# Modulation weights of two transformer blocks read in three stages instead of one

**Profiler page.** One profiled execution on the slowest core, in us unless ns is written; L12 is line 12 of the kernel. 1 busy time (PEld: TensorE's weight loads), 2 busy tenths in 40 slices (PEclk: granted clock), 3 DMA queues, 4 the chain that ended last, 5 costly groups with the idle time before them and its releaser, 6 DMA issues. The chain is left out here.

```text
span 4854.2 us, 53847 instructions
## 1 busy us (share of the span) xinstructions
PE 3816.2 (79%) x19314; PEld 3030.3 (62%) x19314; DVE 2686.0 (55%) x2959; ACT 1895.5 (39%) x2139; POOL 829.3 (17%) x716
## 2 busy tenths in 40 slices
PE   4799979348886829999659999898186785999962
PEld 0588846238886627888547777556164674877752
DVE  0321077734334467999743434289744345988855
ACT  0211035344443216777522233241142124777742
POOL 0000020213231201222220000034152002211102
PEclk8799989679998959999879999879598897999986
DMA  8522160251113319999842222232312646999974
GB/s 361 189 87 74 47 220 10 70 161 49 53 54 114 104 62 354 397 392 397 304 141 89 74 79 69 82 132 91 114 50 83 205 91 243 392 392 392 392 273 185
DMA packets 419289, 857.83 MB, mean 177 GB/s; under 512 B 56000, under 2 KB 165505, under 8 KB 412961
## 3 DMA queue, kind: packets, MB, share of 16 engines
q1 hardware_dynamic: 381648, 739.15, 42.7%
q0 software_dynamic: 28432, 98.37, 5.8%
q10 hardware_dynamic: 9024, 17.83, 1.0%
HBM read 708.84 MB, written 141.70 MB: 175 GB/s over the span
## 5 line engine op out<-in xcount | busy, mean ns | idle before, releaser
L1677 DVE TENSOR_TENSOR exp_w_rest<-exp_raw,exp_w_top 128x2048 fp32r<-128x2048 f32 x384 | 871.7, 2289 | 183.2 <-ACT exp_w_top L1583 182.5
L1583 ACT CAST exp_w_top<-exp_raw 128x2048 fp32r<-128x2048 f32 x384 | 733.7, 1915 | 284.8 <-DMA exp_raw<-in_moe_w 99.4
L1483 PE MATMUL exp_up<-exp_w_top,exp_xt_top 128*128 128x512 f32 x1024 | 407.4, 398 | 3.9 <-issue 2.9
L1484 PE MATMUL exp_up<-exp_w_rest,exp_xt_top 128*128 128x512 f32 x1024 | 405.1, 396 | 0.0
L1485 PE MATMUL exp_up<-exp_w_top,exp_xt_rest 128*128 128x512 f32 x1024 | 405.0, 395 | 0.0
L3368 PE MATMUL proj_acc<-proj_h_top,proj_w_top 128*128 128x512 f32 x800 | 321.7, 402 | 5.8 <-PE proj_acc L3370 5.8
L3370 PE MATMUL proj_acc<-proj_h_top,proj_w_rest 128*128 128x512 f32 x800 | 311.6, 390 | 0.0
L3369 PE MATMUL proj_acc<-proj_h_rest,proj_w_top 128*128 128x512 f32 x800 | 311.5, 389 | 0.0
L1483 PEld LDWEIGHTS exp_up<-exp_w_top,exp_xt_top 128*128 128x128 f32 x1024 | 195.0, 190 | 47.9 <-issue 4.9
L1485 PEld LDWEIGHTS exp_up<-exp_w_top,exp_xt_rest 128*128 128x128 f32 x1024 | 194.9, 190 | 43.9
L1484 PEld LDWEIGHTS exp_up<-exp_w_rest,exp_xt_top 128*128 128x128 f32 x1024 | 195.1, 190 | 42.8
(11 more groups left out here) (550 smaller groups left out, 8571.2 us busy)
## 6 DMA issues: line engine op xcount, KB each, us to landing
exp_raw<-in_moe_w SPq DMA_DIRECT2D x192, 1024.0 KB, 13.4
exp_raw<-in_w_gate SPq DMA_DIRECT2D x64, 1024.0 KB, 9.7
exp_raw<-in_w_up SPq DMA_DIRECT2D x64, 1024.0 KB, 8.6
exp_raw<-in_w_down SPq DMA_DIRECT2D x64, 1024.0 KB, 8.9
mod_w<-in_w_mod SPq DMA_DIRECT2D x48, 1024.0 KB, 17.7
proj_raw<-in_w_in SPq DMA_DIRECT2D x39, 1024.0 KB, 5.3
exp2x_raw<-in_moe_w SPq DMA_DIRECT2D x18, 1024.0 KB, 8.6
scratch_rows<-exp_y POOLq DMA_DIRECT2D x32, 512.0 KB
```

Source lines behind the costliest of these rows:

```text
L1483: pe.matmul(out, l_top, w_top[s][:, cs], start=(kk == 0), stop=False)
L1484: pe.matmul(out, l_top, w_rest[s][:, cs], start=False, stop=False)
L1583: act.copy(w_top[slot(at, u, Q)][:, :], raw[slot(at, u, R)][:, :]).then_inc(top_done, 1)
L1677: dve.tensor_tensor(w_rest[s][:, :], raw[slot(at, u, R)][:, :], w_top[s][:, :].bitcast(F32), ALU.subtract).then_inc(rest_done, 1)
```

**Timings so far.**

| what | us |
|---|---|
| median of 3 runs | 4876.85 |
| lowest, highest | 4870.46, 4881.19 |
| the profiled execution's own time | 4855.74 |
| its span in the trace | 4854.2 |
| PE, DVE, ACT, POOL busy in it | 3816.2, 2686.0, 1895.5, 829.3 |
| first load of the stage after `mod` | at 146.17 |
| `conv` stage, first issue to the next stage's first issue | 887.65 to 1019.41 |
| `pick` stage, likewise | 3103.13 to 3479.18 |

**Computes.**

```python
# first block: a second condition, c_ctx, for the 256 context tokens, only sh1c and sc1c used
sh1, sc1, gt1, sh2, sc2, gt2 = split(silu(c) @ w_mod + b_mod, 6)
p = modulate(x, norm1_g, sh1, sc1) @ w_in          # rms_norm * (1 + scale) + shift
q, k, v, qkv, gate, ab = split(p, IN_SPLIT_POINTS)
q, k, v = split(short_conv(qkv, conv_w))           # silu(sum of three shifted products)
q = l2_normalize(q) * GDN_DK ** -0.5; k = l2_normalize(k)
...                                                # attention, delta rule
x = x + gt1 * (... @ w_out)
x = x + gt2 * expert_choice_ffn(modulate(x, norm2_g, sh2, sc2), ...)
# second block, the same form with c_2, w_mod_2, b_mod_2
mod = silu(c) @ w_mod + b_mod
... u = modulate_2(h, norm1_g, sh1, sc1); proj = u @ w_in
... dsa_attention: for each query the 256 keys with the largest index score
... h = h + g1 * mix; u2 = modulate_2(h, norm2_g, sh2, sc2); h = h + g2 * hier_moe(u2)
```

**Change tried.**

`modulations` gets only the first group of the first block's matrix (`n_g` = 1, one job): 8 tiles, two conditions. The convolution's stage is replaced by `short_conv_l2_modulation`. It has the same twelve blocks, and beside them the 24 tiles of three groups: the other two of the first matrix and the first of the second, through six buffers (`conv_w` in the trace is both the taps and these tiles). SP puts two tiles behind each block's load from the third on. PE takes 16 tiles, then the sums of two blocks, then a tile and a block's sums in turn. All loops are written out. `pick_and_project` reads the 16 tiles of the last two groups of the second matrix, through two buffers laid over `pick_w_raw` and `pick_raw` once these are free; PE multiplies them after its last product, and DVE adds the biases before its last row block. Every number that is read later is written by then: `scratch_mod1` after the convolution is first used in `mix_project_choose`, `scratch_mod2`'s first group in `project_rnn`, the rest in `project_route` and the last `finish`.

The diff, cut to what is spoken of (the old `short_conv_l2` is removed whole; of the new function, what equals it is left out):

```diff
-def modulations(nc, name, jobs):
+def modulations(nc, name, jobs, n_g):
...
-    n_g = NMOD // GROUP
...
+                                         b[0:n_g * GROUP].rearrange("(g q c) -> q g c", q=4, c=BANK)[q:q + 1]).then_inc(inputs_in, 16)
...
+def pick_and_project(nc, name, k, kw, qi_t, causal, dist, pick, c_t, kv_g, w_uk, w_uv, k_t, v, act_t, w, gate_t, out_t, cond, mod_w, mod_b, mod_out):
...
+        m_buf = [w_raw[:, 0:KD, :].rearrange("p k c -> p (k c)"), raw[:, 0:2, :].rearrange("p b c -> p (b c)")]
+        m_bias = rel[:, 0, :].rearrange("p (g c) -> p g c", c=BANK)
+        m_rows = rel[:, 1, :].rearrange("p (g c) -> p g c", c=BANK)
...
+                sp.dma_start(c_in[:, :], columns(cond), allow_slow_non_contiguous=True).then_inc(cond_in, 16)
...
                 sp.wait_ge(added, N)
                 sp.dma_start(dist_row[:, :], dist).then_inc(dist_in, 16)
+                for g in range(2):
+                    for q in range(4):
+                        lo = (g + 1) * GROUP + q * BANK
+                        sp.dma_start(m_bias[32 * q:32 * q + 1, g, :], mod_b[lo:lo + BANK].rearrange("(a c) -> a c", a=1)).then_inc(m_bias_in, 16)
+                sp.wait_ge(w_rest_done, UNITS)
+                sp.wait_ge(rest_done, N_ROWS)
+                for u in range(N_M):
+                    if u >= 2:
+                        sp.wait_ge(m_used, u - 1)
+                    g, kk = u // KD, u % KD
+                    sp.dma_start(m_buf[u % 2][:, :], mod_w[kk * P:(kk + 1) * P, (g + 1) * GROUP:(g + 2) * GROUP]).then_inc(m_in[u % 2], 16)
                 for t in range(FIRST, NT2):
                     sp.wait_ge(picked, t - FIRST + 1)
                     sp.dma_start(pick[t * P:(t + 1) * P, 0:(t + 1) * P], sel_of(t)).then_inc(pick_stored, 16)
+                sp.wait_ge(m_added, 2)
+                for g in range(2):
+                    for q in range(4):
+                        lo = (g + 1) * GROUP + q * BANK
+                        sp.dma_start(mod_out[0:1, lo:lo + BANK], m_rows[32 * q:32 * q + 1, g, :]).then_inc(m_stored, 16)
+                sp.wait_ge(m_stored, 128)
...
+                def modulate(u):
+                    g, kk = u // KD, u % KD
+                    pe.wait_ge(m_in[u % 2], 16 * (u // 2 + 1))
+                    for q in range(4):
+                        last = pe.matmul(IS[32 * q:32 * q + 32, 0, g * BANK:(g + 1) * BANK], c_act[:, kk, :], m_buf[u % 2][:, q * BANK:(q + 1) * BANK],
+                                         start=(kk == 0), stop=(kk == KD - 1))
+                    last.then_inc(m_used, 1)
+                pe.wait_ge(cond_done, 1)
+                for u in range(N_M):
+                    modulate(u)
+                pe.wait_ge(m_used, N_M)
+                pe.sem_inc(m_ready, 1)
...
+                act.wait_ge(cond_in, 16)
+                act.wait_ge(cond_zeroed, 1)
+                act.activation(c_act[:, :, 0], c_in[:, :], ACT.Silu).then_inc(cond_done, 1)
...
+                    if t == NT2 - 2:
+                        dve.wait_ge(m_ready, 1)
+                        dve.wait_ge(m_bias_in, 128)
+                        for g in range(2):
+                            dve.tensor_tensor(m_rows[:, g, :], IS[:, 0, g * BANK:(g + 1) * BANK], m_bias[:, g, :], ALU.add).then_inc(m_added, 1)
...
+def short_conv_l2_modulation(nc, name, k, x_t, conv_w, out_t, conds, groups):
...
+    R = 6
+    HELD = 2 * KD
...
+                def load_x(j):
+                    if j >= 2:
+                        sp.wait_ge(y_done, j - 1)
+                    block_rows = x_t[j * P:(j + 1) * P, :]
+                    sp.dma_start(x[:, j % 2, 1:1 + CTX], block_rows[:, 0:CTX]).then_inc(x_in[j % 2], 16)
+                    sp.dma_start(x[:, j % 2, PADC + 1:PADC + 1 + SEQ], block_rows[:, CTX:T1]).then_inc(x_in[j % 2], 16)
+
+                def load_w(u):
+                    if u >= R:
+                        sp.wait_ge(w_used, u - R + 1)
+                    _, mod_w, _, _, lo = groups[u // KD]
+                    sp.dma_start(w_buf[u % R][:, :], mod_w[u % KD * P:(u % KD + 1) * P, lo:lo + GROUP]).then_inc(w_in[u % R], 16)
+                sp.wait_ge(padded, 1)
+                load_x(0)
+                for i, cond in enumerate(conds):
+                    sp.dma_start(c_in[:, i, :], columns(cond), allow_slow_non_contiguous=True).then_inc(cond_in, 16)
+                for i in range(3):
+                    sp.dma_start(w[:, i, :], columns(conv_w[i]), allow_slow_non_contiguous=True).then_inc(taps_in, 16)
+                load_x(1)
+                for g, (_, _, mod_b, _, lo) in enumerate(groups):
+                    for q in range(4):
+                        sp.dma_start(bias[32 * q:32 * q + 1, g, :], mod_b[lo + q * BANK:lo + (q + 1) * BANK].rearrange("(a c) -> a c", a=1)).then_inc(cond_in, 16)
+                for u in range(4):
+                    load_w(u)
+                for j in range(2, NCB):
+                    load_x(j)
+                    load_w(2 * j)
+                    load_w(2 * j + 1)
+                for j in range(NORM):
+                    sp.wait_ge(unit_done, j + 1)
+                    sp.dma_start(out_t[j * P:(j + 1) * P, :], act_all[:, j, :]).then_inc(stored, 16)
+                sp.dma_start(out_t[NORM * P:NCB * P, :].rearrange("(c p) t -> p c t", p=P), act_all[:, NORM:NCB, :]).then_inc(stored, 16)
+                sp.wait_ge(acc_free, N_G)
+                for g, (_, _, _, mod_out, lo) in enumerate(groups):
+                    for q in range(4):
+                        sp.dma_start(mod_out[0:1, lo + q * BANK:lo + (q + 1) * BANK], rows[32 * q:32 * q + 1, g, :]).then_inc(mod_stored, 16)
+                sp.wait_ge(stored, 16 * (NORM + 1))
+                sp.wait_ge(mod_stored, 64 * N_G)
...
+                dve.memset(c_act[:, :, :, :], 0.0)
+                dve.memset(bias[:, :, :], 0.0)
+                dve.drain().then_inc(padded, 1)
+                dve.wait_ge(taps_in, 48)
+                dve.wait_ge(cond_in, 16 * len(conds) + 64 * N_G)
...
+                def add_bias(g):
+                    dve.wait_ge(acc_ready, g + 1)
+                    dve.tensor_tensor(rows[:, g, :], acc[:, g % 2, :], bias[:, g, :], ALU.add).then_inc(acc_free, 1)
+
+                def scale_unit(j):
+                    dve.wait_ge(root_done, j + 1)
+                    dve.scalar_tensor_tensor(act_all[:, j, :], act_all[:, j, :], float(P) ** -0.5 if j < H2 else 1.0, sq[:, j, :],
+                                             ALU.mult, ALU.mult).then_inc(unit_done, 1)
+                for j in range(NCB):
+                    conv(j)
+                    if j == 8:
+                        add_bias(0)
+                add_bias(1)
+                for j in range(NORM):
+                    scale_unit(j)
+                add_bias(2)
...
+                for j in range(NCB):
+                    act.wait_ge(y_done, j + 1)
+                    act.activation(act_all[:, j, 0:CTX], y[:, j % 2, 1:1 + CTX], ACT.Silu)
+                    act.activation(act_all[:, j, CTX:T1], y[:, j % 2, PADC + 1:PADC + 1 + SEQ], ACT.Silu).then_inc(silu_done, 1)
+                for j in range(NORM):
+                    act.wait_ge(sums_ready, j + 1)
+                    act.activation(sq[:, j, :], sums[:, j % 2, 0:T1], ACT.Ln, bias=eps[:, 0:1]).then_inc(log_done, 1)
+                for j in range(NORM):
+                    act.wait_ge(log_done, j + 1)
+                    act.activation(sq[:, j, :], sq[:, j, :], ACT.Exp, scale=-0.5).then_inc(root_done, 1)
...
+                def modulate(u):
+                    g, kk = u // KD, u % KD
+                    if kk == 0 and g >= 2:
+                        pe.wait_ge(acc_free, g - 1)
+                    pe.wait_ge(w_in[u % R], 16 * (u // R + 1))
+                    for q in range(4):
+                        last = pe.matmul(acc[32 * q:32 * q + 32, g % 2, :], c_act[:, groups[g][0], kk, :], w_buf[u % R][:, q * BANK:(q + 1) * BANK],
+                                         start=(kk == 0), stop=(kk == KD - 1))
+                    last.then_inc(w_used, 1)
+                    if kk == KD - 1:
+                        pe.wait_ge(w_used, u + 1)
+                        pe.sem_inc(acc_ready, 1)
+
+                def square_sums(j):
+                    pe.wait_ge(sq_done, j + 1)
+                    if j >= 2:
+                        pe.wait_ge(log_done, j - 1)
+                    for a, m in PIECES:
+                        last = pe.matmul(sums[:, j % 2, a:a + m], k.ones[:, :], sq[:, j, a:a + m], start=True, stop=True)
+                    last.then_inc(sums_ready, 1)
+                pe.wait_ge(cond_done, 1)
+                for u in range(HELD):
+                    modulate(u)
+                square_sums(0)
+                square_sums(1)
+                for u in range(HELD, N_W):
+                    modulate(u)
+                    if 2 + u - HELD < NORM:
+                        square_sums(2 + u - HELD)
...
```

(10 more changed lines are left out.)

197 lines of the change are left out of this document (85 added, 112 removed).

**Forecast.** The prediction took weight-tile DMA to bound the first stage, DVE, then PE and ACT the convolution, DVE the key choice's end. First stage -101, convolution +12, key choice +5 sum to -84 us: 4792 us, range 4777 to 4820.

**Effect.** Faster: a run takes 1.7% less time than it did.

The changed kernel takes 4786.12 us in the median of four runs (4779.8 to 4787.52), the kernel before 4873.66 in the median of four (4856.99 to 4881.19). The ratio is 0.9826, 95% interval 0.9802 to 0.9849: 87.5 us faster, where 84 were predicted. The profiled execution took 4787.52 us, with a span of 4785.9.

A forecast was written before the change was run, and what follows sets the result against it.

The forecast's parts named there:

- First stage: Stage mod: 40 tiles leave, -99.3 us, earlier start -4, row stores +2.5; sum -101 us, bounds -97 and -104.
- Convolution: Convolution's stage: 24 tiles arrive; 18 to the blocks' end, Ln part +0.5, Exp part -6.5; +12 us, bounds 0 and +33.
- Start: Convolution's start: DVE clears two more buffers and waits for all small inputs; +11 us, bounds +7 and +14.
- signs of being wrong: Wrong if x blocks come late by more than 8 us each, DVE waits for bias rows, or other stages change length.
- Blocks: Convolution's twelve blocks: DMA takes over as the bound at 6.5 us a block; seven of the +18 us, start included.
- Ln part: Convolution's sums and logarithms: a tile between blocks' sums on PE, one table load; 25.5 us against 25.1, +0.5; bound +15.
- Exp part: Convolution's end: one table load instead of eight, -8 us; third bias addition and twelve row stores +1.5; -6.5 us.
- Rival (a): Convolution's stage: POOL's squares hold DVE, PE's low clock slows the Ln part; kernel 4803 to 4826 us; 18 in 100.
- rival (b): Convolution's stage: DVE's floor holds, row issues at 0.3 us; stage costs 0 to 3 us, kernel 4774 to 4783; 13 in 100.
- Key choice: Key choice: 16 tiles fit in 33 us of slack; bias additions +1.5, row stores +3.4; +5 us, bounds +3 and +8.
- Rival (c): Key choice waits for its tiles, kernel slower than before; at 30 us a pair 4919 us; 2 in 100.
- the stages are alike in all, so I take the difference from either: Whole kernel: -84 us taken from the profiled 4855.74 us, giving 4771.7, or from the median 4876.85, giving 4792.9.

The follow-up runs named there:

- bias_late: The changed kernel with DVE waiting for the bias rows only at the first bias addition: 4765.86 us, ratio 0.9787; convolution's stage 149.4 us.
- tiles_last: The changed kernel with PE making all eight sums of squares before the last eight tiles: 4768.48 us, ratio 0.9810; convolution's stage 144.6 us.
- loops_only: The kernel before with only the convolution's loops written out in the change's order, no tiles: 4856.53 against 4860.65 us, ratio 0.9990; stage 120.5 us.
- squares_act: The changed kernel with the convolution's eight squares made by ACT instead of POOL: 4771.9 us, ratio 0.9806; stage 149.3 us.
- three edits: Changed kernel, singly: DVE not awaiting bias rows, 4765.86 us; squares on ACT, 4771.9 us; one tile instead of two behind each block, 4777.93 us.
- a fourth of 4.8: The changed kernel with all eight sums of squares ahead of the last eight tiles on PE: 4768.48 us, ratio 0.9810.
- after_again: The changed kernel run once more, without an edit: 4781.85 us, ratio 0.9832 to the kernel before; sparse attention 237.49 us.
- warm: The changed kernel with PE repeating a held tile's matmuls, 28 times four, after its key choice tiles: 4782.65 us, ratio 0.9831.
- fill: The changed kernel with 32 unneeded matmuls at the start of sparse attention: 4764.25 us, ratio 0.9784; that stage 232.7 us.
- better_fill: The changed kernel with six edits in the convolution's stage and 32 unneeded matmuls at sparse attention's start: 4753.88 us, ratio 0.9755.

**Why the prediction was right.**

The total was right to 6 us (4792, measured 4786.12), its parts less so. The three stages missed by -5.8, +5.9 and -4.4 us; that this adds up to -4.3 is luck. The mechanism is the one forecast: 40 tiles leave a stage that DMA bounds, and the convolution takes its 24 at DMA's pace.

**First stage: -101, measured -106.8**, beyond the bound of -104. The tiles' term (-99.3) stands: the eight left come at 2.49 us. Mis-sized were the start (-4, measured -5.8 for the first load and -1.2 more until the eighth tile) and the stores (+2.5, measured -0.5). Of the 5.8 us, 3.1 are the issues of the eight bias rows (5.71 us before, 2.66 now) and 2.7 their earlier first issue behind the shorter memset. The condition that goes gave nothing of this, although the prediction counts it: its loads stood behind the first four tiles; at most it is in the 1.2 us. For the stores the prediction took the 0.62 of rows of three pieces, and a row of one piece takes 0.29. So the next stage's first load is at 39.4 us and not at 44 to 46.

**Convolution: +12, measured +17.9**, within the bounds.
- Start: +11, measured +10.0. Rows were cheaper (12 in 3.52 us), the three taps dearer (4.00 us instead of 2.29). DVE waits 12.71 us for the bias rows. The prediction lists such a wait among its signs of being wrong, but has its price in the +11. What it did not see: this wait is worth nothing, as `bias_late` shows, since x and the tiles behind it are the pace.
- Blocks: +7, measured +9.7. The step "6.5 us of DMA for each block" is right: 6.63 us in the steady part. The third block began 12.2 us after the first (11.5 predicted), the other nine came 6.77 us apart in the mean, since one of the first took 7.8.
- Ln part: +0.5, measured +3.3. The prediction's own terms (20 for six sums and five tiles, 1.5 for the last Silu, 2.6 for two tables, 2.6 for two Ln) make 26.6 us and not the 25.5 it states, so 1.1 of the miss is in the adding up. The rest is the price of the sums: 2.15 us a block taken, where the earlier trace rows has 4.56 for two; a block's sums and its tile take 3.34 us a step, and the first sums after PE's rest 4.6, so PE sets each step. Against `tiles_last`, whose first Exp comes 22.5 us after the last block instead of 28.4, the tiles between the sums cost 5.9 us.
- Exp part: -6.5, measured -5.1. The table loads' term, -8, is -8.7: from the first Exp to the issue of the last big store it is 13.0 us instead of 21.7, in the changed kernel and in `loops_only` alike. From that issue to the next stage it is 13.4 us instead of 9.7, +3.7 where the prediction put +1.5: the twelve row stores took 9.5 us to issue behind the big store, 0.79 each, not 6. Without any rows it is 11.2 in `loops_only`, so 1.5 of the 3.7 are not theirs.

`loops_only` takes seven table loads out of the Exp loop. It gained 8.7 us up to the last big store's issue, where seven times 1.28 are 9.0. Where ACT switches from Silu to Ln and from Ln to Exp in the changed kernel (877.98 and 903.64 us), the next activation starts 1.30 us after the table load does. The Trainium skill's page "ScalarE: Activation LUTs", section "What ACT_TABLE_LOAD costs", puts 2.66 us on a switch, with a drain in it, which by an estimate from it makes 18.6 us for seven; the traces show no such drain, and here they have the price.

**Rival (a)** has its mechanism and not its price. DVE's instructions are stretched by squares in both kernels, by 1.1 to 1.8 us before and 1.5 to 2.2 us after. That is less than a square's own 2.3 to 3.6 us, while by the Trainium skill's page "SBUF — State Buffer", section "Who interferes with whom", the other engine blocks for the whole instruction. But the stretch falls into the wait for x: `squares_act` removes all of it and gains nothing. The argument that the prediction gave against it (2 us of waiting in each block, in which a square can run) is what the run shows. PE's low clock did rule through the blocks (1.94 us a tile), with no effect, and not in the Ln part beyond its first sums. The upper end of (a)'s times does not follow from its terms: 4792.9 + 21 is 4814, not 4826. In rival (b) the price of the rows came (0.3 us), DVE's floor in the blocks did not.

**Key choice: +5, measured +0.6** in this pair of traces; by the mean of eleven profiles with the tiles in it (375.9 us, 369.6 to 381.4) and three without (373.6, 371.6 to 376.1) it is +2.3; both lie within what one and the same stage varies by. The additions cost their 1.4 us, eight row stores +1.5 instead of +3.4, the same price of a row again. Slack was 26 us of the 33 predicted: PE's last product ends 281.3 us into the stage instead of 271.9, where the prediction allowed 2.6 us for the early Silu and its tables; why it is 9.4 is open. A pair of tiles took 7.1 us, of the 6.5 to 8 predicted. Rival (c) was far off (30 us a pair would by its own terms give 4914, not 4919).

**The rest: 0, measured +20 between the traces.** Here the last of the prediction's signs of being wrong came up, that other stages change length; it was the execution and not the change. The step "the stages are alike in all, so I take the difference from either" failed: the one trace of before was a short execution, at 4855.74 us against medians of 4861 to 4877. Predicted against the profiled execution the result would have been 4771.7, and the changed kernel was profiled at 4787.52 and at 4769.76. The forecast by the median was the one that held. Which stage makes the difference is shown for after (sparse attention, 237.5 or 250.5 us); for the kernel before it is inferred from its times, as no long execution of it was traced.

**What to carry to other kernels.**

Weights that a stage only streams can be moved beside compute that leaves DMA idle, at the price of the DMA time they add where that is the pace; look for the moment when queue and engine cross (here 6.63 against 5.6 us a block), put fewer bytes there and the rest into the stretches after it. Waits and stretches on an engine that then waits for DMA anyway are worth nothing alone: three edits that gave 0, 0 and 4.5 us by themselves gave 17 together with a fourth of 4.8 and 14 tiles instead of 16 ahead of the sums. And before a trace's difference is read as the change's, compare the stages that nobody touched: here one of them moved by more than the largest miss of the forecast.

**What the runs showed of the hardware that was not expected.**

- PE's granted clock in sparse attention rises to 1.00 either 22 to 28 or 59 to 60 us after the stage begins, and in one and the same kernel it did both (25.1 us in `after_again`, 59.2 in the changed kernel's first profile), with PE 73 to 89% busy at 0.50. This moves the stage by 13 us and the kernel by 0.3%. Repeated matmuls put in by hand were followed by a clock of 1.00 after 1.3, 3.1 and 4.4 us in the three runs that had them; in `warm` it fell when PE rested, in `fill` it held until PE was through, in `better_fill` it fell again under the stage's own load. What decides this is open.
- A single-row DMA of 2 KB takes 0.29 to 0.35 us to issue on SP, but 0.79 where twelve stood behind the last big store (9.50 us); one of three pieces takes 0.62 to 0.64 us.
- POOL's square of 128 x 1280 takes 2.32 us when it starts between two DVE instructions and 2.65 to 3.55 us when it starts inside one; the DVE instruction that meets it gets 1.1 to 2.2 us longer either way.
